# Six gate tiles of the merge computed during the attention

**Profile.** The page is one execution under the profiler, slowest core; times in us unless marked ns, Lnnn a source line. Parts: engine busy times, 40 slices in busy tenths (PEclk is TensorE's granted clock), DMA queues, the critical chain, the costliest instruction groups (busy, mean ns, idle before and its releaser), DMA issues.

```text
span 2827.9 us, 34120 instructions
## 1 busy us (share of the span) xinstructions
PE 2594.4 (92%) x14347; PEld 1729.8 (61%) x14347; DVE 1004.2 (36%) x1699; ACT 747.9 (26%) x1229; POOL 662.2 (23%) x198
## 2 busy tenths in 40 slices
PE   8999989889999998889888898889898999999998
PEld 7766777777888542332323333256576866788887
DVE  3357766765232301011011110133486422360332
ACT  3257543624222010010100100032443122421212
POOL 3310653624543000000000000032122023344442
PEclk9999989989999999999999999999998899999999
DMA  4300213203325799999999999963110123332232
GB/s 165 107 29 28 92 61 109 71 2 137 102 91 212 323 410 428 428 428 429 428 429 428 429 429 429 427 240 128 30 34 2 63 79 104 112 103 98 90 104 75
DMA packets 131044, 559.36 MB, mean 198 GB/s; under 512 B 7320, under 2 KB 88672, under 8 KB 103272
## 3 DMA queue, kind: packets, MB, share of 16 engines
q1 hardware_dynamic: 130056, 551.28, 49.5%
q0 software_dynamic: 864, 6.29, 0.6%
HBM read 547.01 MB, written 10.54 MB: 197 GB/s over the span
## 4 chain that ended last, share of the span: by engine, by line
PE 70%; DMA 13%; DVE 8%; ACT 4%; issue 3%; POOL 1%; SPq 0%; DVEq 0%; ACTq 0%; POOLq 0%
DMA S<-in_w_up 11%; PE PS L612 8%; PE PS L614 8%; PE PS L613 8%; PE PS L2280 8%; PE PS L2247 7%; PE PS L2230 2%; PE PS L3550 2%; PE PS L3553 2%; PE PS L3552 2%; PE PS L3388 2%; PE PS L2291 1%; DMA S<-in_w_down 1%; PE PS L621 1%; DMA r_block<-low_parts 1%
## 5 line engine op out<-in xcount | busy, mean ns | idle before, releaser
L2247 PE MATMUL PS<-S 128*64 128x512 f32 x2048 | 457.4, 596 | 73.3 <-DMA S<-in_w_up 69.0
L612 PE MATMUL PS<-r_block,r_block 128*128 128x512 f32 x1040 | 418.7, 403 | 9.3 <-POOL r_block L2603 5.2
L613 PE MATMUL PS<-r_block,r_block 128*128 128x512 f32 x1040 | 406.9, 391 | 0.0
L614 PE MATMUL PS<-r_block,r_block 128*128 128x512 f32 x1008 | 394.0, 391 | 0.0
L2247 PEld LDWEIGHTS PS<-S 128*64 128x64 f32 x2048 | 140.9, 137 | 380.6 <-issue 247.1
L2603 POOL TENSOR_TENSOR r_block<-S,r_block 128x2048 fp32r<-128x2048 f32 x55 | 257.8, 4687 | 487.0 <-ACT r_block L2591 478.3
L492 POOL TENSOR_TENSOR r_block<-S,r_block 128x2048 fp32r<-128x2048 f32 x48 | 222.9, 4644 | 461.0 <-ACT r_block L484 250.0
L2476 POOL TENSOR_TENSOR S<-S 128x1024 f32<-128x1024 f32 x4 | 9.5, 2398 | 975.9 <-DVE S L2464 975.9
L612 PEld LDWEIGHTS PS<-r_block,r_block 128*128 128x128 f32 x1040 | 196.6, 189 | 58.3 <-issue 10.2
L2280 PE MATMUL PS<-S 128*64 128x512 f32 x1024 | 225.3, 597 | 6.3 <-DMA S<-in_w_down 3.0
L613 PEld LDWEIGHTS PS<-r_block,r_block 128*128 128x128 f32 x1040 | 196.8, 189 | 44.3 <-issue 4.8
(11 more groups left out here) (518 smaller groups left out, 3979.7 us busy)
## 6 DMA issues: line engine op xcount, KB each, us to landing
S<-in_w_gate SPq DMA_DIRECT2D x64, 2048.0 KB, 18.0
S<-in_w_up SPq DMA_DIRECT2D x64, 2048.0 KB, 21.0
S<-in_w_down SPq DMA_DIRECT2D x64, 2048.0 KB, 25.6
S<-in_w_in SPq DMA_DIRECT2D x57, 1024.0 KB, 5.3
S<-in_w_up SPq DMA_DIRECT2D x16, 1024.0 KB, 5.5
S<-in_w_down SPq DMA_DIRECT2D x16, 1024.0 KB, 4.9
S<-decay_rows SPq DMA_DIRECT2D x8, 1024.0 KB, 7.0
S<-in_w_out SPq DMA_DIRECT2D x8, 1024.0 KB, 5.2
```

The costliest lines, as they stand in the source:

```text
L612: pe.matmul(out, wh, r32(HT[:, dc, :]), start=(dc == 0), stop=False)
L613: pe.matmul(out, wh, r32(low[:, dc, :]), start=False, stop=False)
L614: mm = pe.matmul(out, wl, r32(HT[:, dc, :]), start=False, stop=(dc == DC - 1))
L2247: mm = pe.matmul(PS[c * CAP:(c + 1) * CAP, 2 + 2 * m + g, :], XE[:, 2 * q + r, e * CAP:(e + 1) * CAP], w[:, r, 1024 * g + 512 * c:1024 * g ...
```

**Old kernel.**

| | us |
|---|---|
| median of three runs | 2857.89 |
| the three runs | 2824.44, 2857.89, 2859.09 |
| span of the profiled execution | 2827.9 |
| TensorE matmul busy | 2594.4 (92%) |
| VectorE / ScalarE / GpSimd busy | 1004.2 / 747.9 / 662.2 |
| window 196 to 265 us (attention): TensorE / VectorE / ScalarE busy of 69 us | 63.56 / 60.24 / 51.79 |
| window 684 to 814 us (merge, mostly): TensorE / GpSimd busy of 130 us | 127.76 / 74.32 |

**Computes.**

```python
h = rmsnorm(x, norm1_w)
p = h @ w_in
qa, ka, va, qkv_g, z, a_f, a_b, b_f, b_b, gate_a, gate_g = split(p)
oa = diff_attention(rope(qa), rope(ka), va, lam)
ya = (rmsnorm(oa, subln_w) * (1.0 - lambda_init)) @ w_proj_attn
og = rmsnorm(gated_delta_rule(forward) + gated_delta_rule(backward), gdn_norm_w)
yg = (og * silu(z)) @ w_proj_gdn
merged = sigmoid(gate_a) * ya + sigmoid(gate_g) * yg
x = x + merged @ w_out
x = x + expert_choice_ffn(rmsnorm(x, norm2_w), ...)
```

**Patch.** Three of the sixteen loads of the merge, gate_a of the first pair and both gates of the second pair, are moved ahead of the gated delta rule's loads. Their six tiles are computed five matmuls a step in the attention's steps 2 to 31, into PSUM bank 5; for that the turned scores use bank 4 alone, and a turning waits for the copy of the one before. ScalarE copies each tile, unscaled, to SBUF; SyncE writes them to DRAM and reads them back into the merge's gate buffer, two tiles ahead of the last z load, four once the first pair is done. In the merge, those three loads drop out, VectorE scales the returned tiles from SBUF, and the splits of the z gate and of the attention's output are put in another order. Three more splits fall inside or just before the attention, one of them (gate_g of the second pair) in a slot in the region of x, beside the first load of the delta rule's group, which was split before the attention.

```diff
@@ -421,22 +421,37 @@
...
             load(("v", j), wide(a["w_in"], C_V, j % 2, j // 2), "v_proj", 4 * (j + 1))
+        MERGE_SRC = ((a["w_proj_attn"], 0), (a["w_proj_gdn"], 0), (a["w_in"], C_GATE_A), (a["w_in"], C_GATE_G))
+        EARLY_GATES = ((0, 2), (1, 2), (1, 3))
+        MERGE = [(k, m) for k in range(4) for m in (2, 3, 0, 1) if (k, m) not in EARLY_GATES]
+
+        def merged(k, m):
+
+            return 2 * MERGE.index((k, m)) + 2
+
+        for n, (k, m) in enumerate(EARLY_GATES):
+            w, c = MERGE_SRC[m]
+            load(("m", k, m), cols(w, c + 256 * k), "eg_proj", 2 * (n + 1))
         for gr in range(2):
...
             load(("z", j), cols(a["w_in"], C_Z + 256 * j), "z_proj", 2 * (j + 1))
-        for k in range(4):
-            for n, (m, w, c) in enumerate(((2, a["w_in"], C_GATE_A), (3, a["w_in"], C_GATE_G),
-                                           (0, a["w_proj_attn"], 0), (1, a["w_proj_gdn"], 0))):
-                load(("m", k, m), cols(w, c + 256 * k), "mg_proj", 8 * k + 2 * (n + 1))
+        for k, m in MERGE:
+            w, c = MERGE_SRC[m]
+            load(("m", k, m), cols(w, c + 256 * k), "mg_proj", merged(k, m))
         for j in range(4):
...
 
+        MERGE_FIRST = ("m",) + MERGE[0]
+        assert where[("m", 1, 3)] % SLOTS == 2
+
         def slot_of(name):
             n = where[name]
-            third = M_DYN + (12288 if n < where[("m", 0, 2)] else 26624)
+            third = M_DYN + (12288 if n < where[MERGE_FIRST] else 26624)
+            if n == where[("m", 1, 3)]:
+                third = M_X
             return at(third if n % SLOTS == 2 else M_RING + (n % SLOTS) * SLOT, *((4, T) if name[0] in ("v", "o") else (DC, 256)))
...
@@ -672,6 +687,9 @@
...
         A_SCALE = 64 ** -0.5
+        EG = 2 * len(EARLY_GATES)
+        EG_OUT = [at(M_X + 2048 + T * t if t < 4 else M_DYN + 4096 + T * (t - 4), T) for t in range(EG)]
+        eg_dram = nc.dram_tensor("early_gates", (P, EG * T), F32, kind="Internal").ap()
 
...
@@ -742,13 +760,13 @@
...
                 pe.wait_ge(*count("at_pd", i + 1))
-                if i < 2:
+                if i == 0:
                     pe.wait_ge(*count("ab_done", 2))
...
                 else:
-                    pe.wait_ge(*count("at_pt", i - 1))
+                    pe.wait_ge(*count("at_pt", i))
                 for kc in range(TC):
-                    mm = pe.transpose(PS[:, 4 + i % 2, kc * P:(kc + 1) * P], pd[:, i % 2, kc * P:(kc + 1) * P], ident)
+                    mm = pe.transpose(PS[:, 4, kc * P:(kc + 1) * P], pd[:, i % 2, kc * P:(kc + 1) * P], ident)
                 mm.then_inc(sem("at_turned"), 1)
...
@@ -761,9 +779,28 @@
...
 
+            def early_gates(s):
+                t, first = divmod(s - 2, 5)
+                if not 0 <= t < EG:
+                    return
+                for r in range(5 * first, min(5 * first + 5, 24)):
+                    dc, part = divmod(r, 3)
+                    name = ("m",) + EARLY_GATES[t // 2]
+                    if r == 0:
+                        await_split(pe, name)
+                        if t:
+                            pe.wait_ge(*count("eg_done", t))
+                    high_w, low_w = parts_of(name)
+                    w = (low_w if part == 2 else high_w)[:, dc, P * (t % 2):P * (t % 2) + P]
+                    x = (HTL if part == 1 else HT)[:, dc, :]
+                    mm = pe.matmul(PS[:, 5, :], r32(w), r32(x), start=(r == 0), stop=(r == 23))
+                    if r == 23:
+                        mm.then_inc(sem("eg_proj"), 1)
+
             for s in range(A_STEPS + 3):
...
                     scores(s)
+                early_gates(s)
                 if s == 1:
...
@@ -826,6 +866,7 @@
...
                             .then_inc(sem("v_done"), 1)
+            split_act(act, ("m",) + EARLY_GATES[1])
             act.wait_ge(*count("ab_gc", 1))
...
@@ -845,7 +886,7 @@
...
                     act.wait_ge(*count("at_pv", i - 1))
-                act.activation(pT[:, i % 2, :], PS[:, 4 + i % 2, :], ACT.Copy).then_inc(sem("at_pt"), 1)
+                act.activation(pT[:, i % 2, :], PS[:, 4, :], ACT.Copy).then_inc(sem("at_pt"), 1)
 
...
@@ -863,6 +904,14 @@
...
                     copy_turned(s - 2)
+                for t in range(EG):
+                    if s == 5 * t + 6:
+                        act.wait_ge(*count("eg_proj", t + 1))
+                        act.activation(EG_OUT[t], PS[:, 5, :], ACT.Copy).then_inc(sem("eg_done"), 1)
+                        if t == 1:
+                            split_act(act, ("m",) + EARLY_GATES[2])
+                        if t == 3:
+                            split_act(act, ("g", 0, 0))
                 if s >= 9 and (s - 9) % TC == 0:
...
@@ -1812,6 +1865,12 @@
...
 
+        def gates_back(sp, k):
+
+            first, last = (0, 2) if k == 0 else (2, 6)
+            o = M_DYN + 8192
+            sp.dma_start(S[:, o:o + T * (last - first)], eg_dram[:, T * first:T * last]).then_inc(sem("eg_back"), 16)
+
         def out_tile(pe, out, w, kh, tc):
...
@@ merge_pe @@
...
+            for k, m in MERGE:
+                await_split(pe, ("m", k, m))
+                if (k, m) == MERGE[0]:
+                    pe.wait_ge(*count("z_scaled", GH))
+                if k == 0 and m == 0:
+                    pe.wait_ge(*count("ot_low", 2))
+                if k == 0 and m == 1:
+                    pe.wait_ge(*count("og_low", 4))
...
@@ -1891,7 +1949,9 @@
...
                 for m in (2, 3, 0, 1):
-                    split_act(act, {2: ("m", k, 3), 3: ("m", k, 0), 0: ("m", k, 1)}.get(m, ("m", k + 1, 2) if k < 3 else ("o", 0)))
+                    if (k, m) not in EARLY_GATES:
+                        n = MERGE.index((k, m)) + 1
+                        split_act(act, ("m",) + MERGE[n] if n < len(MERGE) else ("o", 0))
                     if k == 0 and m == 2:
...
@@ -1926,14 +1986,19 @@
...
                     for j in range(2):
-                        dve.wait_ge(*count("mg_proj", 8 * k + 2 * m + j + 1))
+                        raw = PS[:, 4 + 2 * m + j, :]
+                        if (k, m + 2) in EARLY_GATES:
+                            dve.wait_ge(*count("eg_back", 16 * (k + 1)))
+                            raw = MG_T[:, 2 * m + j, :]
+                        else:
+                            dve.wait_ge(*count("mg_proj", merged(k, m + 2) + j - 1))
                         if k:
                             dve.wait_ge(*count("mg_done", 4 * (k - 1) + 2 * m + j + 1))
-                        dve.tensor_tensor(MG_T[:, 2 * m + j, :], PS[:, 4 + 2 * m + j, :], RSB, ALU.mult).then_inc(sem("mg_scaled"), 1)
+                        dve.tensor_tensor(MG_T[:, 2 * m + j, :], raw, RSB, ALU.mult).then_inc(sem("mg_scaled"), 1)
                 for m in range(2):
...
                         dve.wait_ge(*count("mg_tanh", 4 * k + 2 * m + j + 1))
-                        dve.wait_ge(*count("mg_proj", 8 * k + 4 + 2 * m + j + 1))
+                        dve.wait_ge(*count("mg_proj", merged(k, m) + j - 1))
                         dst = MT[:, 2 * k + j, :] if m == 0 else MG_N[:, j, :]
...
@@ -2025,19 +2090,17 @@
...
             low_parts_back(pool, 1)
-            for j in range(1, 4):
+            for j in range(1, 3):
                 split_pool(pool, ("z", j))
             attention_low_pool(pool, 0)
-            split_pool(pool, ("m", 0, 2))
+            split_pool(pool, ("z", 3))
+            split_pool(pool, MERGE_FIRST)
             attention_low_pool(pool, 1)
-            split_pool(pool, ("m", 0, 3))
             split_pool(pool, ("m", 0, 0))
...
                 group_low_pool(pool, q)
-            split_pool(pool, ("m", 0, 1))
-            for k in range(1, 4):
-                for m in (2, 3, 0, 1):
-                    split_pool(pool, ("m", k, m))
+            for k, m in MERGE[2:]:
+                split_pool(pool, ("m", k, m))
             split_pool(pool, ("o", 0))
...
@@ -3759,7 +3822,14 @@
...
                             .then_inc(sem("low_out"), 16)
+                if n == where[("g", 0, 1)]:
+                    sp.wait_ge(*count("eg_done", 2))
+                    sp.dma_start(eg_dram[:, 0:2 * T], S[:, M_X + 2048:M_X + 2048 + 2 * T]).then_inc(sem("eg_out"), 16)
                 if n == where[("g", 0, 2)]:
+                    sp.wait_ge(*count("eg_done", 4))
+                    sp.dma_start(eg_dram[:, 2 * T:4 * T], S[:, M_X + 2048 + 2 * T:M_X + 2048 + 4 * T]).then_inc(sem("eg_out"), 16)
+                    sp.wait_ge(*count("eg_done", 6))
+                    sp.dma_start(eg_dram[:, 4 * T:6 * T], S[:, M_DYN + 4096:M_DYN + 4096 + 2 * T]).then_inc(sem("eg_out"), 16)
                     sp.wait_ge(*count("ab_rows", 1))
...
@@ -3787,13 +3857,17 @@
...
                     sp.dma_start(S[:, M_DYN:M_DYN + 8 * T], ot_dram).then_inc(sem("ot_back"), 16)
+                    gates_back(sp, 0)
+                if n == where[("m", 1, 1)]:
+                    sp.wait_ge(*count("mg_done", 4))
```

(33 more changed lines are left out.)

**After the run.** Run time went up by 0.76%.

| | before | with the change |
|---|---|---|
| median of 20 runs, us | 2830.7 | 2871.64 |
| range, us | 2824.22 to 2860.56 | 2841.25 to 2878.46 |
| ratio | | 1.0076, 95% interval 1.004 to 1.0112 |
| span of the profiled execution, us | 2827.9 | 2870.0 |

A forecast was written before the change was run, and what follows sets the result against it. TensorE was taken to set the attention's step. Attention +26 us (about 21 plus 5) less 23 us from the merge gave +3 us net and 2860 us, range 2824 to 2872; within 2% had 0.95.

The forecast's parts named there:

- the net of the change: Whole kernel: the merge gives 23 us and the attention takes 26, so +3 us net.
- some 0.4 us free: Attention step of 2.98 us: some 0.4 us of TensorE is left, mostly waiting for the copy ahead of the values.
- The step's size: Attention: five extra matmuls are 1.13 us a step; filling 0.4 leaves +0.7 us over 29 steps, about +21 us.
- 5 us for evictions, splits and the rest: Attention: ScalarE's evictions holding back the next tile and two more 4.6 us GpSimd splits in the loop, +5 us.
- The single bank for turned scores: Attention: TensorE sets the step, so one bank for turned scores costs little.
- The merge's return: Merge: loses 32.6 us of back-to-back matmuls (144 of them), but gives only 23 us because of new waits.
- The waits that were forecast: Merge: about 4 us at the start for GpSimd's splits, about 6 us for the second column pair's returned gates.
- +26 for the attention: Attention: about +21 us from longer steps and +5 us from evictions and splits.
- The way to the other side: Attention: its gaps are wider than read, it takes only 14 us, and the time is 2848 us.

**Why the prediction was right, and which terms were off.**

- **The time.** 2860 us was predicted within 2824 to 2872, with "within 2%" the likeliest; 2871.64 was measured, and a ratio of 1.0076. The sign and the class were right; the net of the change was not: +3 us was forecast, and the ratio stands for some 21 us (11 to 32 by its interval). That the range held is luck: its upper end lies 0.4 us above the measured median, and nine of the twenty times lie above that end. The base was off too: 2860 was built on the three times of before, with a median of 2857.89, while twenty have one of 2830.7.
- **The main cause: gate matmuls that the attention does not hide.** The prediction said that a step of the attention had only some 0.4 us free, that five matmuls of 0.226 us would not fit, and that TensorE would then set the step. That is what happened: a step went from some 2.93 us to 3.75 us with TensorE busy from end to end, which over 29 steps is some 24 of the attention's 33 us (an estimate from the steps). With 22 of each tile's 24 matmuls left out, the attention ended 16.4 us earlier (15.4 from its own start) and the kernel took as long as before the change (ratio 1.0032, 0.9978 to 1.0087). With two matmuls a step instead of five it ended 14.5 us earlier. The other three are paid: they lengthen the step from 3.05 to 3.75 us. The first two are hidden, beside a single bank of turned scores that alone makes the step 3.04 to 3.13 us long; beside two banks this was not tried.
- **The step's size** was taken as +0.7 us; it is 3.75 - 2.93 = 0.82. The five matmuls hold TensorE for 1.27 us, not 5 x 0.226 = 1.13, and the other three groups leave no gap at all. The prediction read the free 0.4 us as mostly a wait for the copy, from one step; in every fourth step it is a wait of 0.50 us for VectorE, ahead of the turning.
- **The term that was too small: 5 us for evictions, splits and the rest.** It came to some 9 us of the 33: a start 4.4 us late, one step of 5.71 us instead of 3.75, and 2.8 us at tile changes. The start and the long step have one cause, which the prediction missed: it gave the splits on GpSimd no price of their own and counted two, in the loop, without the one just ahead of it. That one stretched a 64-column VectorE operation from 0.195 to 4.45 us, and the third pair of scores started 4.4 us late; the third early load's split, in the loop, stretched a 512-column one from 0.75 to 4.94. With the first of these moved into the loop the start was on time, and a one-column operation took 4.56 us in its place. The Trainium skill, in "SBUF — State Buffer", section "SBUF: two separate sides", says that GpSimd and a VectorE operation in a two-port mode, or with two inputs in SBUF while the GpSimd operation reads SBUF too, contend for a shared pair of ports, which is an exclusive lock held for a whole instruction; this trace agrees, 4.45 us beside a split of 4.50. The trace of before had it already: a 512-column VectorE operation there took 5.09 us beside a split in the merge, 0.68 without one. The waits for ScalarE's evictions are 0.55 to 0.57 us at each of five tile changes, 2.8 us. The single bank for turned scores, which the prediction called cheap, cost 3.9 us when tried alone; in the changed kernel there is no gap left in which it would show. These parts are read from the timeline and were not each isolated within the changed kernel. With almost no matmuls left the attention still ended 16.6 us later than before, so what comes with the matmuls costs more where TensorE's longer step does not cover it.
- **The merge's return** was put at 23 us of 32.6; 23.8 us came back. The waits that were forecast are there: 0.88, 2.16 and 1.13 us around the first pair (about 4 in the forecast), and 4.76 us for the split behind the second pair's gates (about 6).
- **Missing altogether:** the z gate's low parts. Its first two tiles end 5.4 us later, relative to the end of the delta rule, than before. With the return of the first two gate tiles issued one load later that shrank to about 2.9 us (a stretch of 14.0 us instead of 16.5, 11.1 before); the rest is open.
- **The sum.** Attention +33.0, delta rule -2.6 (not explained; the stage took 376.2 to 381.4 us in the seven profiled executions), low parts +5.4, merge -23.8, router and experts -0.7: +11.3 us at the end of the experts. The prediction had +26 for the attention, -23 for the merge and nothing else. The +11.3 us lie at the low end of what the ratio stands for; up to 5 us may be the delta rule's variation.
- **The way to the other side** that was named, wider gaps in the attention, did not come: the gap was 0.4 us, as read.

**What to carry to other kernels.**

Before work is moved into a stage as filler, take TensorE's start-to-start sum there: the free room is the step minus that sum, here 0.4 us, and what exceeds it lengthens the step: three matmuls more took it from 3.05 to 3.75 us. Count the helpers of the moved work too: with nearly all of the moved matmuls left out, the experts ended at 1867.5 us against 1868.3 before, so the splits, evictions, the DRAM trip and the single bank by themselves cost about as much as the merge gave back. Had two matmuls a step been placed instead of five, the matmuls themselves would have been nearly free, but the rest of the bill would have stayed, and 30 steps of two hold only two of the six tiles. Look in the trace before the change for what a helper does to other engines: the stretched VectorE operations were there to be seen.

**What the runs showed of the hardware.**

- A GpSimd split of 2048 columns held up some of the VectorE operations that began beside it, until it ended: one of 64 columns took 4.45 us, one of a single column 4.56 us, against 0.195 and 0.22 us otherwise. Not all of them: in the changed kernel's merge an operation with one input from PSUM took its usual 0.69 us beside such a split, and the next one, with all inputs in SBUF, took 2.35 us instead of 0.68, until just behind the split's end.

```profile
718.32 4.61 POOL L507 TENSOR_TENSOR r_block<-S,r_block 128x2048 fp32r<-128x2048 f32 x1 [6.28 <-ACT r_block L499]
...
720.52 0.69 DVE L1832 TENSOR_TENSOR S<-PS,S 128x512 f32<-128x512 f32 x1 [3.36 <-PE PS L629]
...
721.12 2.35 DVE L1821 SCALAR_TENSOR_TENSOR S<-S 128x512 f32<-128x512 f32 x1
```

- In the changed kernel the granted clock of TensorE was near 1.2 of 2.4 GHz behind two idle stretches: after 6.31 us of waiting it was 0.53 from 177.3 to 184.2 us, where four score matmuls were busy 2.08 us instead of 1.13 (1.00 from 184.2 on); after 6.16 us it was 0.55 from 686 to 693 us, where sixteen low matmuls took 6.51 us instead of 3.96. Behind the 3.30 us of waiting before the change those took 3.96. So long a wait is not needed for it: at the start of the attention before the change, where the longest wait was 1.99 us, the clock was 0.50 from 175.58 to 180.34 us.
- The part behind the first block's experts, the same code in all kernels, took 957 to 960 us in four of the seven profiled executions and 988 to 990 in three. In the two of them that are compared here the granted clock over 100 us of it was 0.79 and 0.52; why it was lower in one is open. That is larger than the effect under study, so the stages were compared by marks ahead of it.
